# Gated delta rule of the first mixer: both token blocks scored without a wait between them; gate, merge and last projection in one stage

### What is the reference?

```python
def gated_delta_rule(q, k, v, beta, g):            # 4 heads of 128
    ...
    gc = jnp.cumsum(chunk3(g), axis=-1)
    decay = jnp.exp(jnp.where(incl, gc[..., :, None] - gc[..., None, :], -jnp.inf))
    kb = k * beta[..., None]
    vb = v * beta[..., None]
    a = jnp.where(strict, jnp.einsum('bhncd,bhnmd->bhncm', kb, k) * decay, 0.0)
    rhs = jnp.concatenate([vb, kb * jnp.exp(gc)[..., None]], axis=-1)
    sol = lax.linalg.triangular_solve(a + eye, rhs, left_side=True, lower=True, unit_diagonal=True)
    qk = jnp.einsum('bhncd,bhnmd->bhncm', q, k) * decay
    q_dec = q * jnp.exp(gc)[..., None]
    k_dec = k * jnp.exp(gc[..., -1:] - gc)[..., None]
    ...

    o_g = rmsnorm(o_g, gdn_norm_g) * jax.nn.silu(g_z.reshape(B, S, GDN_HEADS, GDN_HEAD_DIM))
    merged = jax.nn.sigmoid(gate_sb) * (o_sb @ w_sb_up) + jax.nn.sigmoid(gate_gdn) * (o_g @ w_gdn_up)
    return merged @ w_mix_out                      # added to x; cross-attention follows
```

### What does the change do?

In `gdn_chunks` each block's key and query scores get banks of their own (2, 3 and 4, 5). The cumulative sums and the sums over the block are made first, by four small matmuls, and the factors of the keys come from them instead of from the full decay tile, so that ScalarE instead of VectorE scales the transposed keys and values out of PSUM. The masks of `lt` and `qk_t` become one bias of large negative numbers ahead of the exponential. Dummy matmuls (`keep_warm`) stand in more places, and the first two groups of the inverse are transposed before the second block is done. The high and low parts of the stick-breaking output are made inside this stage.

`gdn_gate` and `merge_branches` go. `MergedBranches` runs at the head of `project_residual`, without barriers in between: TensorE first does the stick-breaking half of three merge chunks; the head norms are kept as 4 rows of 256 instead of 128 rows of 1024, and spread by matmuls; the gate goes head by head. The first three chunks of the last projection take each merged tile as it is ready. Long runs of removed lines, which stand in the listing above, are cut to their first.

```diff
--- before.py
+++ after.py
@@ -444,11 +444,13 @@
     last.then_inc(k.w.used, 1)
-def project_residual(k, parts, gain, after, tokens=None):
+def project_residual(k, parts, gain, after, tokens=None, make=None):
     S, stale = k.stage()
-    first = k.w.taken
+    first = k.w.taken + (KT if make else 0)
+    base = 4 if make else 0
     with ExitStack() as ctx:
         squares, root = k.sbuf(ctx, "squares", KT, T), k.sbuf(ctx, "root", TB)
         table_load = k.sbuf(ctx, "table_load", 1)
@@ -456,10 +458,14 @@
             @block.sync
             def _(sp):
                 clear(sp, stale)
+                if make:
+                    make.load(sp)
                 k.w.load_ahead(sp, first, KT - 1)
             @block.scalar
             def _(act):
+                if make:
+                    make.scalar(act, S)
                 act.activation(table_load[:, :], k.const("ones")[:, 0:1], ACT.Sqrt)
                 for i in range(KT):
                     if i < KT - 1:
@@ -471,27 +477,39 @@
                     if tokens is not None:
                         act.activation(tokens[:, i, :], k.x[:, i, :], ACT.Copy, scale=k.column(gain, i))
                 act.wait_ge(S["sums_ready"], 1)
-                act.activation(root[:, :], k.ps[:, 4, 0:TB], ACT.Sqrt, bias=k.eps(), scale=1.0 / D)\
+                act.activation(root[:, :], k.ps[:, 4 - base, 0:TB], ACT.Sqrt, bias=k.eps(), scale=1.0 / D)\
                    .then_inc(S["root_ready"], 1)
             @block.tensor
             def _(pe):
-                for i in range(KT):
+                if make:
+                    make.tensor(pe, S)
+                    first_three = [k.w.arrived(pe) for _ in range(3)]
+                    for t in range(KT):
+                        pe.wait_ge(S["parts_ready"], t + 1)
+                        for i, tiles in enumerate(first_three):
+                            last = product(pe, k.ps[:, base + i, 0:T], tiles[:, t, :], parts[:, t, :], start=t == 0,
+                                           stop=t == KT - 1)
+                            if t == KT - 1:
+                                last.then_inc(k.w.used, 1)
+                for i in range(3 if make else 0, KT):
                     if i >= 4:
                         pe.wait_ge(S["x_ready"], i - 3)
-                    feature_tiles(k, pe, i % 4, parts, k.w.arrived(pe))
+                    feature_tiles(k, pe, base + i % 4, parts, k.w.arrived(pe))
                 pe.wait_ge(S["most_added"], 1)
                 pe.wait_ge(S["squares_ready"], KT)
                 for tb in range(TB):
                     for t in (0, KT - 1):
-                        last = pe.matmul(k.ps[:, 4, tb:tb + 1], squares[:, t, P * tb:P * tb + P], k.const("ones")[:, 0:1],
+                        last = pe.matmul(k.ps[:, 4 - base, tb:tb + 1], squares[:, t, P * tb:P * tb + P], k.const("ones")[:, 0:1],
                                          start=t == 0, stop=t > 0)
                 last.then_inc(S["sums_ready"], 1)
-                keep_warm(k, pe, 4, 0)
+                keep_warm(k, pe, 4, base + 1 if make else 0)
             @block.vector
             def _(v):
                 own = Steps(v, S["vector_steps"])
+                if make:
+                    make.vector(v, S, own)
                 def behind(i):
                     if 0 < i < KT - 1:
@@ -508,7 +526,7 @@
                 for i in range(KT):
                     v.wait_ge(k.w.used, first + i + 1)
-                    v.tensor_tensor(k.x[:, i, :], k.x[:, i, :], k.ps[:, i % 4, 0:T], ALU.add).then_inc(S["x_ready"], 1)
+                    v.tensor_tensor(k.x[:, i, :], k.x[:, i, :], k.ps[:, base + i % 4, 0:T], ALU.add).then_inc(S["x_ready"], 1)
                     if i:
                         behind(i - 1)
                     if i < KT - 1:
@@ -1083,8 +1101,8 @@
     return k.const(f"inner{first}")[:, 64 * (level - first):64 * (level - first) + 64]
-def start_tensor(k, pe, S, u, groups):
-    for g in range(groups):
+def start_tensor(k, pe, S, u, which):
+    for g in which:
         pe.wait_ge(S["level0"], g + 1)
         if g >= 2:
             pe.wait_ge(S["inverse_started"], g - 1)
@@ -1141,9 +1159,9 @@
         last.then_inc(S["updates_ready"], 1)
-def invert_scalar(k, act, S, x, groups):
+def invert_scalar(k, act, S, x, which):
     size = x.shape[2]
-    for g in range(groups):
+    for g in which:
         act.wait_ge(S["level0_transposed"], g + 1)
         act.activation(x[:, g, :, :], k.ps[:, 3 * (g % 2), 0:P * size].rearrange("p (h n) -> p h n", n=P),
                        ACT.Copy).then_inc(S["inverse_started"], 1)
@@ -1216,7 +1234,8 @@
         sums = sb("gc_columns", 2, H)
         edge = sb("exp_gc_columns", 2, H)
         decay = sb("decay_t", 2, H, P)
-        grown = sb("exp_gc_rows", 2, H, P)
+        grown = sb("exp_gc_rows", H, P)
+        tail, bias = sb("exp_to_end_columns", 2, H), sb("not_upto", P)
         lt, qk_t = sb("lt", 2, H, P), sb("qk_t", 2, H, P)
         x, pc = sb("inverse", 4, 2, P), sb("product", 2, 2, 64)
@@ -1235,33 +1254,47 @@
             @block.tensor
             def _(pe):
+                def transposes(tb, bank):
+                    tok = slice(P * tb, P * tb + P)
+                    for h in range(H):
+                        cols = slice(P * h, P * h + P)
+                        pe.transpose(k.ps[:, bank, cols], kk(h)[:, tok], k.const("identity"))
+                        last = pe.transpose(k.ps[:, bank + 1, cols], vv(h)[:, tok], k.const("identity"))
+                    last.then_inc(S["tokens_ready"], 1)
                 for tb in range(TB):
+                    pe.matmul(k.ps[:, 5, 2 * H * tb:2 * H * tb + H], k.const("upto"), m["decay"][:, 1, tb, :],
+                              start=True, stop=True)
+                    last = pe.matmul(k.ps[:, 5, 2 * H * tb + H:2 * H * tb + 2 * H], k.const("ones"), m["decay"][:, 1, tb, :],
+                                     start=True, stop=True)
+                last.then_inc(S["sums_ready"], 1)
+                transposes(0, 6)
+                for tb, (bank_k, bank_qk) in enumerate(((2, 3), (4, 5))):
                     tok = slice(P * tb, P * tb + P)
                     if tb:
-                        pe.wait_ge(S["scores_read"], tb)
-                    pe.wait_ge(S["wide"], tb + 1)
+                        pe.wait_ge(S["sums_out"], 2)
                     for h in range(H):
                         cols = slice(P * h, P * h + P)
-                        pe.matmul(k.ps[:, 0, cols], wide_g[:, tb, h, :], k.const("upto"), start=True, stop=True)
...
+                        pe.matmul(k.ps[:, bank_k, cols], kk(h)[:, tok], kk(h)[:, tok], start=True, stop=True)
+                        pe.matmul(k.ps[:, bank_qk, cols], kk(h)[:, tok], q(h)[:, tok], start=True, stop=True)
+                    pe.wait_ge(S["wide"], tb + 1)
                     if tb:
-                        pe.wait_ge(S["tokens_out"], tb)
+                        pe.wait_ge(S["tokens_out"], 1)
                     for h in range(H):
                         cols = slice(P * h, P * h + P)
-                        pe.transpose(k.ps[:, 6, cols], kk(h)[:, tok], k.const("identity"))
-                        last = pe.transpose(k.ps[:, 7, cols], vv(h)[:, tok], k.const("identity"))
-                    last.then_inc(S["tokens_ready"], 1)
-                pe.wait_ge(S["scores_read"], TB)
-                keep_warm(k, pe, 6, 0)
-                start_tensor(k, pe, S, u, 4)
+                        pe.matmul(k.ps[:, 6 * tb, cols], wide_g[:, tb, h, :], k.const("upto"), start=True, stop=True)
+                        last = pe.matmul(k.ps[:, 6 * tb + 1, cols], wide_b[:, tb, h, :], k.const("identity"),
+                                         start=True, stop=True)
+                    last.then_inc(S["scores_ready"], 1)
+                pe.wait_ge(S["scores_read"], 1)
+                transposes(1, 1)
+                keep_warm(k, pe, 3, 0)
+                start_tensor(k, pe, S, u, (0, 1))
+                pe.wait_ge(S["grown"], 1)
+                keep_warm(k, pe, 6, 6)
+                start_tensor(k, pe, S, u, (2, 3))
+                keep_warm(k, pe, 3, 6)
                 invert_tensor(k, pe, S, lt_groups, x, u, pc, 4)
-                pe.wait_ge(S["tokens_out"], TB)
                 pe.wait_ge(S["inverse_updated"], 4 * (LEVELS - 1))
                 for h in range(H):
                     cols = slice(P * h, P * h + P)
@@ -1288,14 +1321,36 @@
             @block.scalar
             def _(act):
-                for tb in range(TB):
-                    act.wait_ge(S["scores_ready"], tb + 1)
-                    act.activation(grown[:, tb, :, :], four(k.ps[:, 0, :]), ACT.Exp)\
-                       .then_inc(S["grown"], 1)
+                def decays(tb):
                     act.wait_ge(S["log_decay"], tb + 1)
                     act.activation(decay[:, tb, :, :], decay[:, tb, :, :], ACT.Exp).then_inc(S["decays"], 1)
```

(264 more changed lines are left out.)

56 lines of the change are left out of this document (removed).

### What did one profiled run look like?

How to read it: one execution, slowest core, us unless ns; L and a number is a source line. 1 busy time by engine, 2 the same in 40 slices (tenths; PEclk the granted TensorE clock), 3 DMA queues, 4 the chain that set the end, 5 groups by cost and what they waited for, 6 DMA issues and landing times. The chain is left out here.

```text
span 2579.2 us, 40811 instructions
## 1 busy us (share of the span) xinstructions
PE 2230.4 (86%) x16036; PEld 1847.2 (72%) x16036; DVE 1674.5 (65%) x3191; ACT 989.8 (38%) x1894; POOL 561.3 (22%) x553
## 2 busy tenths in 40 slices
PE   8986798967777777778999999999999694999998
PEld 7976797923333233326999978999999583888998
DVE  7675755666766676646667674666766748657666
ACT  5551434533333333334444344434434442004443
POOL 0000000677777777771000000000000003000000
PEclk9988899999989999999999958999999896999999
DMA  6530353699999999993655501565455340002653
GB/s 207 171 99 1 98 166 97 223 379 409 409 409 409 410 409 405 409 409 120 193 181 182 164 1 58 180 185 176 156 184 184 92 137 26 3 3 66 193 180 118
DMA packets 140317, 509.43 MB, mean 198 GB/s; under 512 B 15968, under 2 KB 16608, under 8 KB 139744
## 3 DMA queue, kind: packets, MB, share of 16 engines
q1 hardware_dynamic: 65824, 237.32, 29.4%
q0 software_dynamic: 73728, 268.47, 26.2%
q10 hardware_dynamic: 576, 1.05, 0.1%
HBM read 505.72 MB, written 1.05 MB: 196 GB/s over the span
## 5 line engine op out<-in xcount | busy, mean ns | idle before, releaser
L182 ACT ACTIVATE weights_high<-weights 128x1024 fp32r<-128x1024 f32 x436 | 460.5, 1059 | 549.7 <-PE ps L218 415.4
L216 PE MATMUL ps<-moving_high,weights_high 128*128 128x256 f32 x2224 | 638.0, 287 | 20.5 <-DVE moving_low L1433 13.5
L190 DVE TENSOR_TENSOR weights_low<-weights,weights_high 128x1024 fp32r<-128x1024 f32 x419 | 513.7, 1228 | 200.3 <-ACT weights_high L182 197.9
L1738 PE MATMUL ps<-v_rows,subkeys 128*128 128x512 f32 x1024 | 495.3, 638 | 166.8 <-ACT subkeys L1792 166.8
L217 PE MATMUL ps<-moving_low,weights_high 128*128 128x256 f32 x2224 | 632.5, 284 | 0.0
L218 PE MATMUL ps<-moving_high,weights_low 128*128 128x256 f32 x2224 | 632.3, 284 | 0.0
L1738 PEld LDWEIGHTS ps<-v_rows,subkeys 128*128 128x128 f32 x1024 | 200.5, 203 | 460.4 <-issue 460.2
L1898 DVE CUSTOM_DVE_ANT_0 u_rows<-u_rows,ps 128x1024 f32<-128x1024 f32 x256 | 308.8, 1219 | 233.0 <-DMA u_rows<-in_peer_u,experts 232.6
L216 PEld LDWEIGHTS ps<-moving_high,weights_high 128*128 128x128 f32 x2224 | 430.1, 193 | 25.3 <-issue 24.1
L217 PEld LDWEIGHTS ps<-moving_low,weights_high 128*128 128x128 f32 x2224 | 430.0, 193 | 0.5
L218 PEld LDWEIGHTS ps<-moving_high,weights_low 128*128 128x128 f32 x2224 | 429.7, 193 | 0.0
(11 more groups left out here) (540 smaller groups left out, 3317.1 us busy)
## 6 DMA issues: line engine op xcount, KB each, us to landing
weights<-in_l_ffn SPq DMA_DIRECT2D x264, 512.0 KB, 4.2
weights<-in_w_in SPq DMA_DIRECT2D x44, 512.0 KB, 3.8
weights<-in_l_in SPq DMA_DIRECT2D x24, 512.0 KB, 4.3
weights<-in_l_rkv SPq DMA_DIRECT2D x24, 512.0 KB, 3.6
weights<-in_w_ckv SPq DMA_DIRECT2D x16, 512.0 KB, 3.5
weights<-in_w_pq SPq DMA_DIRECT2D x16, 512.0 KB, 3.5
weights<-in_w_up_pair SPq DMA_DIRECT2D x8, 512.0 KB, 3.6
weights<-in_w_mix_out SPq DMA_DIRECT2D x8, 512.0 KB, 3.9
```

What stands on the lines that cost most here:

```text
L182: act.activation(self.high[:, c % SPLIT, :], self.raw[:, c % RING, :], ACT.Copy)\
L190: v.tensor_tensor(self.low[:, c % SPLIT, :], self.raw[:, c % RING, :], self.high[:, c % SPLIT, :].bitcast(F32), ALU.subtract).then_inc(sel ...
L216: pe.matmul(out, lhs.high, rhs.high, start=start, stop=False)
L1738: last = pe.matmul(k.ps[:, 2 * tb + half, :], diagonal[:, i % DIAGONALS, :], v_rows[:, i % V_RING, 512 * half:512 * half + 512], start=i < ...
```

### What were the times without the change?

| | |
|---|---|
| median of 3 runs | 2563.52 us (2562.38 to 2571.79) |
| the profiled execution: time, span | 2581.42 us, 2579.2 us |
| PE busy | 2230.4 us, 86% |
| DVE busy | 1674.5 us, 65% |
| ACT busy | 989.8 us, 38% |
| mean granted TensorE clock | 0.931 |

### What happened to the run time?

The kernel now needs 1.5% less time.

The changed kernel takes 2530.74 us (median of 4 runs, 2522.16 to 2533.32) beside 2567.24 us for the one before (4 runs). The ratio is 0.9851, 95% interval [0.9834, 0.9869]: 38 us less, or 34 to 43.

What follows compares the result with a forecast made beforehand. The prediction took turns between engines, not one engine, to bound the changed stretch. Savings of 20 us and 14 us made 34, less 3 for new waits and lower clock, giving 2532 us, range 2520 to 2545.

Steps and rivals of the forecast that it cites:

- The head: From the stage's start to the inverse's first masked product: product near 19 us instead of 39.7, 20 us saved.
- The walk in between: New order with old durations before the inverse: first block's scores finished near 10 us into the stage, second's near 15.
- The scaling on ScalarE: Ahead of the inverse, scaling of keys and values moves from VectorE to ScalarE: about 8 us of VectorE's time.
- The inverse stays as it is.: The inverse and the solve behind it were to stay as they are, with no saving.
- the forecast's risk for the merge: Clock stays at 1.2 GHz through the merge's and projection's 16 chunks because TensorE pauses; costs up to 46 us.
- The merged stage: From the delta rule's last output to the last residual tile: about 55 us for 69.6, 14 us saved.
- The reciprocal over 256 columns: In the gate, one reciprocal over 256 columns should take a quarter of the 6.55 us over 1024 columns.
- The merge was to go at about 2.8 us a tile: In the merge, VectorE sets the pace, about 2.8 us a tile, hardly quicker than TensorE's 2.88 us.
- The projection's chunks: In the last projection, chunks were to come each 2.4 us instead of each 2.85 us.
- The three interleaved chunks: Three chunks of the last projection were to fill the tail behind the last merge; no separate size given.
- The 3 us taken off for new waits and a lower clock at the joints: At the joints of the changed stages, new waits and lower clock were to cost 3 us of the 34.
- The rival: Merge and projection stay at 1.2 GHz, costing up to 46 us, time about 2576 us; chance of slower 0.03.

### Why was the prediction right, and where it was not?

The cause of the 38 us is two independent savings, in two stretches that were chains of turns between engines. With only the new `gdn_chunks` the kernel took 0.9911 of the time before, with only the merged gate, merge and projection 0.9932, with both 0.9851.

The forecast was 31 us less and 2532 us; measured were 38 us less (34 to 43) and 2530.74 us. The saving was larger than forecast. That the time itself was met within 2 us is in part luck: the forecast started from 2563.52 us, and with one more run the kernel before has 2567.24.

**The head (`gdn_chunks` up to its inverse), forecast at 20 us.** The forecast had the first masked product of the inverse 19 us into the stage instead of about 40; it came 18.4 us after the last attention output instead of 40.1. The walk in between was right too: the scores of the two blocks were to be finished near 10 and 15 us, and were at 10.0 and 14.5. The forecast put this on the order of the work, and that is mostly so: with the old order kept and the clock held full by 3, 13 and 16 dummy matmuls in the waits, the product came after 33.8 us. So in these traces the clock alone was worth 6.3 of the 21.7 us; the size is uncertain, since the whole kernel with those dummies was only 2 us faster (at most 5.6), and with only the merged stage changed the old head took 38.2 instead of 40.1 us. The other 15.4 us, between two traces at full clock, are the new order and the moved and reduced work of VectorE. The scaling is 4.3 us of them, as the next paragraph tells; how the other 11 us divide between the wait between the blocks that is gone and the smaller work on the masks (VectorE is busy 13.9 us up to the product instead of 23.4) was not tested.

**The scaling on ScalarE.** The forecast counted about 8 us of VectorE's time moved. This term was too large: put back on VectorE, the scaling kept it busy 6.0 us longer, and the product came only 4.3 us later, because 1.7 us of it went into VectorE's idle time.

**"The inverse stays as it is."** This held, 18.3 us at full clock, but the forecast took for granted what in these traces hung on the dummy matmuls. Without the dummy matmuls TensorE waited 2.27 us shortly ahead of the inverse; the new order reached it 0.4 us earlier, the clock fell to 0.50 for it, and it took 28.8 us. The kernel then had a ratio of 0.9884 instead of 0.9851, 8.5 us more. With the scaling back on VectorE, dummies in place, a pause of 2.35 us at the start of the inverse came with a mean clock of 0.52 over its 28.6 us. The clock was the forecast's risk for the merge; it was really the inverse that stood at risk. The Trainium skill, "TensorE: Matmul & The Clock Gate", section "Why this matters for your kernels", advises keeping the pauses between bursts of matmuls short and TensorE continuously busy to get back to the full clock; the first half agrees with the 10.5 us that the dummies save in the inverse. For the second the traces differ by place. In the kernel before TensorE worked without a pause from 221.0 to 225.5 us, and the clock rose from 0.50 to 1.00 there. In both low inverses TensorE also worked almost without a pause (busy 27.82 of 28.60 us and 28.43 of 28.80 us), and the clock stayed at 0.50, in one to the end and in the other until 1.5 us before it.

**The merged stage, forecast at 14 us.** From the delta rule's last output to the last residual tile it saved 14.5 us (70.1 to 55.7), in three pieces: 6.6 in the gate, 2.4 in the merge, 5.5 in the projection. No run took these pieces apart; what follows on the gate and the merge is read from the rows of the two traces. The sum was right, but not all its terms:

- The reciprocal over 256 columns was to take a quarter of 6.55 us and took 1.74 us. This term was right, and its 4.8 us are most of the gate's 6.6. The Trainium skill, "VectorE: DVE Perf Modes", section "Why `tensor_reduce` can't reduce along partition axis", has each partition as a lane of its own, streaming along the free dimension; the trace agrees, since 4 partitions of 256 cost about a quarter of 128 partitions of 1024.
- The merge was to go at about 2.8 us a tile, hardly quicker than 2.88. It went at 2.40. That term was mis-sized. From the rows, both branches are gated in one instruction, after whose start the next begins 0.60 us later instead of 0.78, and a wait of 0.16 us for a matmul in each tile is gone, since TensorE has three chunks ready when the first tile is gated; that is 0.34 of the 0.48 us.
- The projection's chunks were to come each 2.4 us instead of 2.85. From the first to the last tile they came each 2.2, with VectorE instead of TensorE at the limit: it has no idle time from the second tile to the last.
- The three interleaved chunks were to fill the tail behind the last merge. TensorE does work through that tail, but the interleaving is not what fills it, and that step failed. They wait for the low part of the third chunk's weights and start at 269.86 us, with the merge nearly over; the last merged tile is ready at 273.6, and the first residual tile comes only at 277.9. Run one after the other, the same three chunks gave the first residual tile 1.1 us after the last merged tile's low part instead of 4.7 us, then one each 2.85 us instead of about 2.2, and the last one in the same time (104.0 us for the whole stretch, 103.9 with them interleaved). What the projection gained is that it begins without a barrier while the merge ends, not that it interleaves. TensorE is at the limit in either order: up to the last residual tile it was busy 19.4 of 20.2 us with the chunks interleaved and 19.9 of 19.9 us with them in order.

**The 3 us taken off for new waits and a lower clock at the joints** were not needed: the changed stretch lost 35.8 us in the trace against a sum of 34. The rival, a clock of 1.2 GHz through the merge and projection, did not come: the granted clock was 1.00 in both, and 0.89 in the gate ahead of them.

### What carries over to other kernels?

In a chain of turns between engines, walk the new order with the old durations, but give VectorE's moved work only the part that does not fit into its idle time. When waits are shortened ahead of a dense run of small matmuls, look at the granted clock of that run: a few dummy matmuls before it were worth 10.5 us in it in one trace here and 8.5 us of the timed runs, while dummies longer than the waits they filled put the first product 4 us later. An interleaving that waits at its head for all of its inputs is no interleaving; look for the time of its first matmul.

### What did the runs show of the hardware?

- The inverse took 17.9 to 18.5 us in the seven traces in which its clock was 1.00 throughout, and 28.6 and 28.8 us in the two in which it was 0.52 and 0.50, although TensorE hardly paused in it. At the start of one low inverse stood a wait of 2.35 us; shortly ahead of the other stood one of 2.27 us, in 18 us in which TensorE was busy 13.1 us instead of 17.2.
- Waits alone do not tell where the clock falls. Behind the inverse it fell to 0.50 in the kernel with only the new `gdn_chunks` and stayed at 1.00 in the full change, with the same work of TensorE there. In the gate of the full change it was 0.50 from 247.5 to 249.0 us, although TensorE had been busy without a break since 240 us. What decided it in these places stays open.
- An untouched stretch took 605.8 to 610.0 us in seven traces and 623.1 and 623.4 us in two, with one phase at 1.2 GHz of 88.8 us in the longer and 64.8 us in the shorter of the two looked at. What decides that length is not settled; it is enough to spoil a comparison of two whole spans by 13 us.
